# Layer 2 attention of a two-layer hybrid trunk: the two maps of a head combined before the value product

## What was changed

Layer 2 gets steps of its own: one step is one query tile of one head, with both maps. The two exponentials of a tile go side by side into one of four places in `maps` (the buffer `a1`). In the next step VectorE forms the reciprocals of both row sums in one operation, the factor (row sum of the first) x (minus lam) x (reciprocal of the second), and with it replaces the first map by first + factor x second. One step later TensorE turns this one map, ScalarE copies all turned tiles, and one step later TensorE multiplies by the values; VectorE scales the product by the reciprocal of the first row sum. ScalarE squares a head's three tiles in one operation without an accumulated sum, and VectorE sums the squares. The layer 1 path keeps its steps, and loses only its cases for layer 2.

```diff
+MAPS = 2
+PAIRS_OF_MAPS = HEADS * NT
+TURN_LAG, OUT_LAG = 2, 3
+DIFF_TURNED_BY = "sss"
+def diff_steps():
+    for s in range(PAIRS_OF_MAPS + OUT_LAG):
+        def pair(behind):
+            return s - behind if 0 <= s - behind < PAIRS_OF_MAPS else None
+        yield pair(0), pair(1), pair(TURN_LAG), pair(OUT_LAG)
...
+        for scores, combined, turned, out in diff_steps() if l else ():
+            if scores is not None:
+                for m in range(MAPS):
+                    g.add(("S", l, MAPS * scores + m), "s")
+            if turned is not None:
+                g.add(("pT", l, turned), DIFF_TURNED_BY[turned % NT])
+            if out is not None:
+                g.add(("o", l, out), "v")
+        for scores, turned, outs, sums, columns, conv in () if l else attention_steps():
             for u in scores:
                 g.add(("S", l, u), "s")
             for u in turned:
-                g.add(("pT", l, u), TURNED_READERS[l][u % 3])
+                g.add(("pT", l, u), TURNED_BY[u % 3])
...
+        maps = a1[:, :].rearrange("p (b m k) -> p b m k", b=4, m=MAPS)
...
+            def diff_attention():
+                is_read(pe, ("qT", 1, HEADS - 1))
+                is_read(pe, ("kT", 1, HEADS - 1))
+                for scores, combined, turned, out_of in diff_steps():
+                    if scores is not None:
+                        h, t = scores // NT, scores % NT
+                        keys = keys_of(t)
+                        for m in range(MAPS):
+                            part = slice(DK * m, DK * m + DK)
+                            product(opened(("S", 1, MAPS * scores + m))[:, 0:keys.stop - keys.start],
+                                    [(qT[part, h, tile(t)], kT[part, h, keys])], True)
+                    if turned is not None:
+                        out = opened(("pT", 1, turned))
+                        pe.wait_ge(sem("maps_combined"), turned + 1)
+                        turn(out, [maps[:, turned % 4, 0, tile(j)] for j in range(1 if turned % NT == 0 else 3)])
+                    if out_of is not None:
+                        h, t = out_of // NT, out_of % NT
+                        out = opened(("o", 1, out_of))
+                        is_read(pe, ("pT", 1, out_of))
+                        product(out[:, 0:DV], [(pTbuf[:, out_of % 4, j, :], v_o[:, s, DV * h:DV * h + DV])
+                                               for j, s in enumerate([0] if t == 0 else [1, 2, 3])], True)
...
-                if h is not None:
-                    is_read(act, ("o", 1, 2 * NT * (h + 1) - 1))
-                    for t in range(NT):
-                        k = NT * h + t
-                        mark(act.activation(scratch[:, P * k:P * k + P], o_o[:, t, DV * h:DV * h + DV], ACT.Square, scale=DV ** -0.5,
-                                            accum_out=small[:, 0, k:k + 1]))
+                is_read(act, ("o", 1, NT * h + NT - 1))
+                act.activation(scratch[:, P * NT * h:P * NT * h + P * NT].rearrange("p (t e) -> p t e", t=NT), o_o[:, :, DV * h:DV * h + DV],
+                               ACT.Square, scale=DV ** -0.5).then_inc(sem("output_squares"), 1)
+            def diff_attention():
+                first = len(attention_units(0))
+                for scores, combined, turned, out_of in diff_steps():
+                    if scores is not None:
+                        n = P if scores % NT == 0 else 3 * P
+                        for m in range(MAPS):
+                            u = MAPS * scores + m
+                            act.wait_ge(sem("negmax_ready"), first + u + 1)
+                            if m == 0 and scores >= 4:
+                                is_filled(act, ("pT", 1, scores - 4))
+                            done(act.activation(maps[:, scores % 4, m, 0:n], psum(("S", 1, u))[:, 0:n], ACT.Exp, bias=negmax[:, u:u + 1],
+                                                accum_out=rowsum[:, u:u + 1]))
+                    if turned is not None and DIFF_TURNED_BY[turned % NT] == "s":
+                        n = 1 if turned % NT == 0 else 3
+                        is_filled(act, ("pT", 1, turned))
+                        if turned >= 4:
+                            is_filled(act, ("o", 1, turned - 4))
+                        done(act.activation(pTbuf[:, turned % 4, 0:n, :].rearrange("p a b -> p (a b)"), psum(("pT", 1, turned))[:, 0:n * P], ACT.Copy))
+                    if out_of is not None and out_of % NT == 0 and out_of:
+                        output_squares(out_of // NT - 1)
+                output_squares(HEADS - 1)
+                act.wait_ge(sem("output_sums"), HEADS)
+                act.activation(small[:, 1, 0:NT * HEADS], small[:, 0, 0:NT * HEADS], ACT.Sqrt, bias=eps[:, 0:1]).then_inc(sem("output_stds"), 1)
...
-                        if m == 0:
-                            w = NOPE if l == 0 else DV
-                            dst = (o_e if l == 0 else o_o)[:, t, w * h:w * h + w]
-                            is_filled(ve, ("o", l, u))
-                            done(ve.tensor_scalar(dst, psum(("o", l, u))[:, 0:w], rinv[:, u:u + 1], None, ALU.mult))
-                        else:
-
-                            link(scaled(rinv[:, u:u + 1], rinv[:, u:u + 1], lam[:, 5:6]))
-                            dst = o_o[:, t, DV * h:DV * h + DV]
-                            is_filled(ve, ("o", l, u))
-                            is_read(ve, ("o", l, u - 1))
-                            done(ve.scalar_tensor_tensor(out=dst, in0=psum(("o", l, u))[:, 0:DV], scalar=rinv[:, u:u + 1],
-                                                         in1=dst, op0=ALU.mult, op1=ALU.add))
+                        is_filled(ve, ("o", 0, u))
+                        done(ve.tensor_scalar(o_e[:, t, NOPE * h:NOPE * h + NOPE], psum(("o", 0, u))[:, 0:NOPE], rinv[:, u:u + 1], None, ALU.mult))
...
+            def diff_attention():
+                first = len(attention_units(0))
+                def output_sums(h):
+                    ve.wait_ge(sem("output_squares"), h + 1)
+                    ve.tensor_reduce(out=small[:, 0, NT * h:NT * h + NT], in_=scratch[:, P * NT * h:P * NT * h + P * NT].rearrange("p (t e) -> p t e", t=NT),
+                                     axis=AX.X, op=ALU.add).then_inc(sem("output_sums"), 1)
+                for scores, combined, turned, out_of in diff_steps():
+                    if scores is not None:
+                        n = P if scores % NT == 0 else 3 * P
+                        for m in range(MAPS):
+                            u = MAPS * scores + m
+                            is_filled(ve, ("S", 1, u))
+                            ve.tensor_reduce(out=negmax[:, u:u + 1], in_=psum(("S", 1, u))[:, 0:n], axis=AX.X, op=ALU.max,
+                                             negate=True).then_inc(sem("negmax_ready"), 1)
+                    if combined is not None:
+                        u = MAPS * combined
+                        is_read(ve, ("S", 1, u + 1))
+                        link(ve.reciprocal(rinv[:, u:u + 2], rowsum[:, u:u + 2]))
+                        link(ve.scalar_tensor_tensor(out=rinv[:, u + 1:u + 2], in0=rowsum[:, u:u + 1], scalar=lam[:, 5:6], in1=rinv[:, u + 1:u + 2],
+                                                     op0=ALU.mult, op1=ALU.mult))
+                        n = P if combined % NT == 0 else 3 * P
+                        ve.scalar_tensor_tensor(out=maps[:, combined % 4, 0, 0:n], in0=maps[:, combined % 4, 1, 0:n], scalar=rinv[:, u + 1:u + 2],
+                                                in1=maps[:, combined % 4, 0, 0:n], op0=ALU.mult, op1=ALU.add).then_inc(sem("maps_combined"), 1)
+                    if turned is not None and DIFF_TURNED_BY[turned % NT] == "v":
+                        n = 1 if turned % NT == 0 else 3
+                        is_filled(ve, ("pT", 1, turned))
+                        if turned >= 4:
+                            is_filled(ve, ("o", 1, turned - 4))
+                        done(ve.tensor_copy(pTbuf[:, turned % 4, 0:n, :].rearrange("p a b -> p (a b)"), psum(("pT", 1, turned))[:, 0:n * P]))
+                    if out_of is not None:
+                        h, t = out_of // NT, out_of % NT
+                        is_filled(ve, ("o", 1, out_of))
+                        done(ve.tensor_scalar(o_o[:, t, DV * h:DV * h + DV], psum(("o", 1, out_of))[:, 0:DV], rinv[:, MAPS * out_of:MAPS * out_of + 1],
+                                              None, ALU.mult))
+                        if t == 1 and h:
+                            output_sums(h - 1)
+                output_sums(HEADS - 1)
+                ve.wait_ge(sem("output_stds"), 1)
+                r = small[:, 1, 0:NT * HEADS]
+                link(ve.reciprocal(r, r))
+                for h in range(HEADS):
+                    x = o_o[:, :, DV * h:DV * h + DV]
+                    scaled(x, x, over(r[:, NT * h:NT * h + NT], DV)).then_inc(sem("o_normed"), 1)
```

(88 more changed lines are left out.)

## The program it belongs to

```python
def diff_mixer(h, P, o_idx, lambda_init, ctx):
    ...
    o = attend(q, k, v, DIFF_DK ** -0.5)          # softmax of each of the two maps, times v
    ...
    o = o[..., 0, :] - lam.astype(o.dtype) * o[..., 1, :]
    o = rms_norm(o, P['od_subln_g'][o_idx]) * (1.0 - lambda_init)
    return o.reshape(b, s, DIFF_OUT) @ P['od_w_o'][o_idx], cache
```

## Baseline

| what | value |
|---|---|
| median of 3 runs | 1133.12 us (1129.92 to 1133.53) |
| span of the profiled execution | 1126.3 us, 20777 instructions |
| TensorE busy | 971.2 us (86%) |
| VectorE busy | 493.9 us (44%) |
| ScalarE busy | 334.2 us (30%) |
| chain that ended last | PE 49%, DMA 28%, DVE 14%, ACT 3% |
| mean granted TensorE clock | 0.946 |

### One profiled run, no edit

One profiled execution on the slowest core, in us unless ns is written; L12 is line 12 of the kernel. 1 busy time (PEld: TensorE's weight loads), 2 busy tenths in 40 slices (PEclk: granted clock), 3 DMA queues, 4 the chain that ended last, 5 costly groups with the idle time before them and its releaser, 6 DMA issues.

```text
span 1126.3 us, 20777 instructions
## 1 busy us (share of the span) xinstructions
PE 971.2 (86%) x7714; PEld 643.1 (57%) x7714; DVE 493.9 (44%) x1295; ACT 334.2 (30%) x883; POOL 137.1 (12%) x193
## 2 busy tenths in 40 slices
PE   5899889999589888878869999998976898788877
PEld 3456645565445555555548888776544555554554
DVE  2079876531653333333340224587136443233335
ACT  3221353540513222222240101466023322222222
POOL 1400150000311010000010053200022010010000
PEclk8999999999689999989989999998987999999999
DMA  9999745783198999999882333200224999999994
GB/s 351 294 307 352 272 131 195 262 291 112 38 362 359 417 416 416 419 418 418 356 262 79 109 112 120 67 2 2 75 75 182 376 417 417 418 416 418 418 418 159
DMA packets 84912, 302.08 MB, mean 268 GB/s; under 512 B 5540, under 2 KB 34448, under 8 KB 68464
## 3 DMA queue, kind: packets, MB, share of 16 engines
q1 hardware_dynamic: 81584, 291.03, 66.8%
q0 software_dynamic: 2832, 8.61, 2.6%
q10 hardware_dynamic: 432, 1.57, 0.3%
HBM read 291.87 MB, written 9.32 MB: 267 GB/s over the span
## 4 chain that ended last, share of the span: by engine, by line
PE 49%; DMA 28%; DVE 14%; issue 3%; ACT 3%; POOL 1%; SPq 1%; DVEq 0%; ACTq 0%; POOLq 0%
PE banks L682 27%; DMA ring<-in_moe_w_up_dram 27%; PE banks L994 5%; DVE a L1564 5%; PE banks L691 4%; PE banks L1038 3%; PE banks L720 2%; DVE a L1499 2%; PE banks L989 2%; PE banks L1017 1%; DVE rt L1499 1%; PE banks L1057 1%; PE banks L1022 1%; DMA bc<-in_moe_be_dram 1%; DVE xT L1595 1%
## 5 line engine op out<-in xcount | busy, mean ns | idle before, releaser
L682 PE MATMUL banks<-ring,h_and_rows 128*128 128x256 f32 (+1 forms) x720 | 155.3, 379 | 2.3 <-ACT h_and_rows L1210 1.6
L682 PEld LDWEIGHTS banks<-ring,h_and_rows 128*128 128x128 f32 x720 | 136.0, 193 | 22.2 <-DMA ring<-in_ev_w_in_dram 2.4
L1262 ACT ACTIVATE a<-banks 32x256 f32<-32x256 f32 (+1 forms) x208 | 88.2, 424 | 197.3 <-PE banks L1017 98.7
L1595 DVE SCALAR_TENSOR_TENSOR xT<-banks,mod,xT 128x128 f32<-128x128 f32 x352 | 118.5, 409 | 55.8 <-PE banks L1038 55.8
L1038 PE MATMUL banks<-a 128*128 128x384 f32 x352 | 126.9, 504 | 3.7 <-ACT a L1262 3.3
L682 PE MATMUL banks<-h_and_rows,ring 128*128 128x384 f32 x384 | 127.9, 493 | 1.6 <-ACT h_and_rows L1210 1.6
L1499 DVE TENSOR_TENSOR a<-a,banks 64x128 f32<-64x128 f32 (+1 forms) x64 | 21.7, 340 | 237.4 <-ACT a L1245 237.4
L994 PE MATMUL banks<-ring,a 128*32 128x128 f32 x2560 | 91.2, 302 | 39.6 <-DMA ring<-in_moe_w_up_dram 37.6
L994 PEld LDWEIGHTS banks<-ring,a 128*32 128x32 f32 x2560 | 80.3, 122 | 64.4 <-issue 61.3
L682 PEld LDWEIGHTS banks<-h_and_rows,ring 128*128 128x128 f32 x384 | 73.0, 192 | 53.6 <-issue 3.5
L2172 POOL COPY a<-a 128x256 f32 (+1 forms) x60 | 38.7, 645 | 422.1 <-PE banks L994 206.3
(11 more groups left out here) (292 smaller groups left out, 1131.1 us busy)
## 6 DMA issues: line engine op xcount, KB each, us to landing
ring<-in_ada_w_dram SPq DMA_DIRECT2D x44, 1024.0 KB, 8.6
ring<-in_moe_w_gate_dram SPq DMA_DIRECT2D x44, 1024.0 KB, 16.6
ring<-in_moe_w_up_dram SPq DMA_DIRECT2D x44, 1024.0 KB, 18.6
ring<-in_moe_w_down_dram SPq DMA_DIRECT2D x44, 1024.0 KB, 17.9
h_and_rows<-in_moe_w_gate_dram SPq DMA_DIRECT2D x20, 1024.0 KB, 15.9
h_and_rows<-in_moe_w_up_dram SPq DMA_DIRECT2D x20, 1024.0 KB, 18.0
h_and_rows<-in_moe_w_down_dram SPq DMA_DIRECT2D x20, 1024.0 KB, 16.2
ring<-in_od_w_qkv_dram SPq DMA_DIRECT2D x12, 1024.0 KB, 5.4
```

The lines of the kernel that those rows point to most:

```text
L682: mm = pe.matmul(out, lhsT, rhs, start=(k == 0), stop=(k == len(pairs) - 1))
L1262: ins = act.activation(y_pair[q % BUFFERS][row:row + rows, width * b:width * b + width], work[3][rows * b:rows * b + rows, 0:width], ACT.Copy)
L1595: ins = ve.scalar_tensor_tensor(out=xT[:, c, a:b], in0=work_banks(l)[pair + k][:, a:b], scalar=mcol(l, 5, c, j), in1=xT[:, c, a:b], op0=AL ...
```

## Timing with the edit

Change in run time: -0.66%.

| | before | after |
|---|---|---|
| median of 4 runs each | 1133.32 us (1129.92 to 1133.92) | 1124.39 us (1123.34 to 1125.11) |
| span of the profiled execution | 1126.3 us | 1121.4 us (its own time 1123.34 us) |
| first scores to first normalisation of layer 2 | 62.42 us | 53.99 us |

The ratio is 0.9934, 95% interval 0.992 to 0.9947: 8.9 us less by the medians, 7.5 by the ratio, and faster by more than 0.3%. The stage that the change touches is 8.43 us shorter. It is taken in both traces from the start of the first score product to the start of the first normalisation of the outputs. In the profiled execution after the change it began 2.5 us later than before (721.46 against 718.93 us), though nothing ahead of it was changed, and what lies behind it took 1.0 us longer, so the two spans differ by 4.9 us and not by 8.43.

The account below looks back on a forecast made before the run. TensorE was taken to bound layer 2's attention at 58 us, then VectorE at about 47 plus some 4 us of waits, 51 in all. About 7 us less turned 1133.1 into 1126.0 us, between 1120.5 and 1130.5.

Parts of the forecast that it names:

- TensorE as the bound before: Layer 2's attention: TensorE sets the pace, busy 40.00 of the steady 40 us, VectorE 35.31 and ScalarE 28.91.
- About 20 us less for TensorE, 58 to 38: Layer 2's attention: halved turns (18.1 us) and value products (28.8) give 23.5 us, about 20 of it as pace.
- VectorE as the next bound: Layer 2's attention after the change: VectorE becomes the bound, at about 47 us of work, with TensorE at about 38.
- The sum for VectorE: Layer 2's attention: 20.9 us removed, 16.8 added (combinations 12.4, sums of squares 4.4), so VectorE goes from 51 to about 47.
- About 4 us of waits and of filling and emptying the pipeline: Layer 2's attention: some 4 us of waits and a longer pipeline on VectorE's 47 give 51 against 58, about 7 us gained.
- The case in which the kernel becomes slower: Layer 2's attention: VectorE waits in a longer chain and a falling TensorE clock eat all 7 us, about 1137; slower 0.07.
- One for one to the end: After layer 2's attention: no transfer ends the stage, so what it saves moves the rest of the kernel forward one for one.

## Review

### Why the prediction was right

Forecast were 1126.0 us, between 1120.5 and 1130.5, by TensorE giving up the pace to VectorE; measured were 1124.39.

The main cause of the 8.9 us: TensorE set the pace of layer 2's attention, and combining the two maps before the turn halves its turns and value products there. The stage went from 62.42 to 53.99 us, and TensorE's busy time in it from 58.40 to 41.34 us. With the turns and products made twice, all else as in the changed kernel, the kernel took 1129.31 us beside 1129.78 for the kernel before: the gain was gone, so it is not the new steps nor the other engines' lighter work that brought it. How the gain divides between turns and products was not tried.

- TensorE as the bound before: right. With only VectorE's copies moved to ScalarE, the kernel before kept its time (1129.03 us beside 1129.78), though VectorE had 7.5 us less to do in the stage.
- About 20 us less for TensorE, 58 to 38: somewhat too much. The stage's matmuls take 41.34 us, 17.1 less. The prediction halved 28.8 us of products and 18.1 of turns and took these for sums of durations; they are busy time, in which the overlap within each group is already left out. By halving the counts the products went to 17.0 us and the turns to 10.9, not to 14.4 and 9.1: a single one lasts about as long as before (280 ns beside 275, and 288 beside 286), but they overlap less. In the steady part TensorE was no longer the bound, so the missing 3 us cost nothing there.
- VectorE as the next bound: right. It is busy for 38.58 of the steady 40 us, where it was 35.31, and the chain of waits runs over its lines. With eight copies of turned tiles given back to it the stage was 4.4 us longer (58.38 us); about 3.2 us of that goes with the copies (0.46 us for a steady head), and 1.2 came with a lower TensorE clock in one head.
- The sum for VectorE: the combinations were put at 12.4 us and measured 12.7 (9.9 + 2.8), the sums of squares 4.4 and 4.4. The step that forms the factor (before, the product at L1499, shown below) was taken as unchanged; it became another kind of operation, of 219 ns in place of 159, and 5.3 us in place of 3.8. VectorE's busy time in the stage is 48.61 us, where about 47 were predicted: 1.6 us too little.
- About 4 us of waits and of filling and emptying the pipeline, hence 7 us of gain in all: this is the term that was mis-sized, and no row stood behind it. The part of the stage in which the engine that sets the pace is not busy was 4.0 us before (62.42 less 58.40, TensorE) and 5.4 after (53.99 less 48.61, VectorE), so 1.4 us were added and not 4. The gain of the stage is 58.40 less 48.61, 9.8 us, less these 1.4: 8.43 us. So 2.6 us too much for waits stand against 1.6 us too little for VectorE's work, and that the forecast came within 2 us of the measured time is in part the luck of two errors with opposite signs.
- Why the waits are few: in the steady part a head takes 6.17 us on VectorE with hardly a wait, against 7.26 before on TensorE. The steps place each maximum, combination and product far enough apart that VectorE finds its input ready: in the steady 40 us the chain runs over TensorE for 0.1% only. Eight times 1.09 is 8.7 us, near the 8.43 measured, but that nearness is chance in part: only five periods are of 6.17 us and gave 5.5 us of it; the other 3 us are of the first two heads (5.4 and 5.8 us) and the two ends of the stage.
- The case in which the kernel becomes slower, through waits in the longer chain and a lower TensorE clock: it did not come in the changed kernel, where the granted clock was 1.00 over the whole stage. It did show, for one head, in the kernel with copies back on VectorE (0.66 over 5 us). The prediction counted three short operations before each combination; there are two, the reciprocals and the factor, together 0.31 us of the chain.
- One for one to the end: borne out within the scatter. 8.4 us of the stage stand beside 8.9 us by the medians; the interval of the ratio goes from 6.0 to 9.1 us. With a third of the copies on VectorE the stage was 4.0 us shorter than before the change and the median 3.6; with the squares summed by ScalarE 9.9 and 11.3.

On the size of a combination: the Trainium skill, VectorE: DVE Perf Modes, in the section on the TRN2 errata, gives (N+151)/0.96 ns for an fp32 tensor_tensor addition of N elements, checked there at 512 and 2048; at 384 elements that is 557 ns as an estimate. The normalisation, a tensor_tensor of that width, agrees within about 1% with a median of 551 ns; the combination, a scalar_tensor_tensor, takes 619 and lies above it.

```profile
L1547 DVE TENSOR_TENSOR a<-a,small x8: 550/551/559, 775.5 to 778.7; 128x384 f32<-128x384 f32 x8
```

What stays open: how much faster the kernel would be with less work on VectorE. With the squares summed by ScalarE the stage fell by 1.44 us only, since TensorE's turns, products and scores came into the chain between VectorE's operations; which of those waits a further delay of the steps would take away was not tried. The Trainium skill, Perfetto Trace Analysis, in its section on optimizing Scalar and DVE operations, says that moving work to ScalarE may make sense where VectorE is saturated; the stage of 52.55 us agrees in direction.

### What to carry to other kernels

Two maps that meet the same values can be combined before the product, and that halves turns and products; it pays where TensorE is the engine without gaps in that stretch, and only down to the next engine's sum. Add up that engine's instructions by their pitch (the time from one start to the next) for the new work, one unit of the loop at a time, here 7.26 us a head on TensorE before and 6.17 on VectorE after, and count the filling and the end of the pipeline by themselves. Each consumer runs a step or more behind its producer here, and the change then added 1.4 us of waits; but the room was narrow: with 0.46 us a head less for VectorE the head became only 0.32 us shorter, as TensorE came into the chain. Work moved off an engine that is not the bound gains nothing until it becomes the bound: 7.5 us less for VectorE left the kernel before at its time.

### What the runs showed of the hardware

A scalar_tensor_tensor with a per-partition scalar took longer than a tensor_tensor by about as much at one element as at 384, 60 and 68 ns: the difference lies in a fixed part. On one element it took 219 ns, for the factor that combines the maps, where the kernel before had a tensor_tensor of 159.

```profile
L1499 DVE TENSOR_TENSOR rinv<-rinv,lam 128x1 f32<-128x1 f32 x24 | 3.8, 159 | 0.8
```

At 128 and 384 columns the combination took 352 and 619 ns; the tensor_tensor of 384 columns in the normalisation took 551.

In the kernel with a third of the copies on VectorE the granted clock was 1.00 while TensorE was busy for 4.58 of 6 and 3.03 of 4 us, and then 0.66 over the next 5 us; a mean between its two levels, 2.4 GHz and 1.2. Four score matmuls of 384 columns took 1.65 us there, against 0.92 at full clock:

```profile
766.55 1.65 PE L693 MATMUL banks<-a 64*128 64x384 f32 x4
```

The changed kernel kept 1.00 through its whole stage with TensorE busy for 41.34 of 53.99 us. What tells the two apart was not tried.
